# Another tile order in the last block of the first projection of a decoder layer

**Profile.** How to read it: one execution, slowest core, us unless ns; L and a number is a source line. 1 busy time by engine, 2 the same in 40 slices (tenths; PEclk the granted TensorE clock), 3 DMA queues, 4 the chain that set the end, 5 groups by cost and what they waited for, 6 DMA issues and landing times.

```text
span 395.6 us, 4533 instructions; the slowest of 8 cores (381.0 to 395.6 us)
## 1 busy us (share of the span) xinstructions
PE 292.4 (74%) x1531; PEld 179.6 (45%) x1531; DVE 237.6 (60%) x554; ACT 147.7 (37%) x370; POOL 107.5 (27%) x109
## 2 busy tenths in 40 slices
PE   5979997799979999999671777519746075466554
PEld 1656763646756668678541422215222042222222
DVE  2689883965898713358759444694346953444342
ACT  3433224273955615012553332333233242222233
POOL 2000001404497100003860734306322053231000
PEclk9989999956987859999966759968965576555556
DMA  7999999999970396898999999999999999999991
GB/s 204 354 336 312 326 338 303 308 311 327 331 274 2 98 370 145 256 323 281 296 326 343 340 346 341 342 340 340 311 335 338 347 337 345 335 334 331 326 317 41
DMA packets 22491, 117.82 MB, mean 298 GB/s; under 512 B 3522, under 2 KB 3522, under 8 KB 12994
## 3 DMA queue, kind: packets, MB, share of 16 engines
q0 software_dynamic: 9504, 67.11, 50.5%
q1 hardware_dynamic: 12818, 50.35, 39.2%
q10 hardware_dynamic: 146, 0.07, 0.1%
HBM read 117.26 MB, written 0.26 MB: 297 GB/s over the span
## 4 chain that ended last, share of the span: by engine, by line
DMA 37%; PE 33%; DVE 15%; ACT 5%; POOL 5%; issue 4%; POOLq 0%; SPq 0%; DVEq 0%; ACTq 0%
DMA ring<-in_experts,expert 17%; DMA ring<-in_experts,half_row 8%; DMA ring_more<-in_experts,expert 7%; PE bank L1552 5%; PE bank L1209 3%; DMA wv_raw<-in_w_v 3%; PE bank L1211 3%; PE bank L1210 3%; PE bank L1407 2%; POOL taps L508 2%; PE bank L1394 2%; DMA x<-in_x 2%; DVE ada_early L818 2%; PE bank L1378 2%; PE bank L1276 2%
## 5 line engine op out<-in xcount | busy, mean ns | idle before, releaser
L1552 PE MATMUL bank<-ring,diag 128*64 128x256 f32 x352 | 68.8, 532 | 51.9 <-ACT diag L792 51.0
L1178 DVE CUSTOM_DVE_ANT_0 dot_junk<-ring,h_tok 128x1024 f32<-128x1024 f32 x44 | 53.4, 1226 | 57.9 <-DMA ring<-in_experts,expert 56.0
L561 POOL DMA_INDIRECT ring<-in_experts,expert x42 | 45.8, 1090 | 109.4 <-PE bank L1552 58.2
L1552 PEld LDWEIGHTS bank<-ring,diag 128*64 128x64 f32 x352 | 35.4, 186 | 88.2 <-issue 85.5
L1552 PE MATMUL bank<-ring_more,diag 128*64 128x256 f32 x160 | 34.0, 552 | 28.3 <-ACT diag L792 28.3
L788 ACT ACTIVATE gelu<-dots 128x1 f32<-128x1 f32 x64 | 12.8, 200 | 91.4 <-DVE dots L1178 91.4
L1178 DVE CUSTOM_DVE_ANT_0 dot_junk<-ring_more,h_tok 128x1024 f32<-128x1024 f32 x20 | 24.3, 1224 | 28.4 <-DMA ring_more<-in_experts,expert 28.2
L1552 PEld LDWEIGHTS bank<-ring_more,diag 128*64 128x64 f32 x160 | 16.4, 192 | 46.4 <-issue 45.2
L500 POOL TENSOR_TENSOR wv_lo<-wv_raw,wv_hi 128x512 fp32r<-128x512 f32 x8 | 13.2, 1661 | 69.8 <-DVE hs_lo L873 64.2
L561 POOL DMA_INDIRECT ring_more<-in_experts,expert x20 | 21.8, 1089 | 35.2 <-PE bank L1552 33.5
L792 ACT ACTIVATE diag<-half_sum,coef 128x64 f32<-128x64 f32 x64 | 22.3, 348 | 11.3 <-PE bank L1552 9.5
(11 more groups left out here) (290 smaller groups left out, 521.0 us busy)
## 6 DMA issues: line engine op xcount, KB each, us to landing
ada_raw<-in_ada SPq DMA_DIRECT2D x18, 512.0 KB, 11.9
wa_raw<-in_w_a SPq DMA_DIRECT2D x8, 896.0 KB, 10.1
ada_early<-in_ada SPq DMA_DIRECT2D x12, 512.0 KB, 14.5
wqo_raw<-in_w_qo SPq DMA_DIRECT2D x8, 512.0 KB, 10.9
wout<-in_wout SPq DMA_DIRECT2D x4, 1024.0 KB, 12.3
wq<-in_wq SPq DMA_DIRECT2D x4, 1024.0 KB, 10.2
wg<-in_g SPq DMA_DIRECT2D x4, 1024.0 KB
ada_wide<-in_ada SPq DMA_DIRECT2D x3, 1024.0 KB, 10.3
```

The source lines that it names most:

```text
L561: pool.indirect_dma_start(out=ring_slot(n), out_offset=None, in_=experts, in_offset=bass.IndirectOffsetOnAxis(ap=expert[:, pair, k:k + 1], ...
L1178: V.tensor_tensor_reduce(out=dot_junk[:, n % 2, :], in0=ring_slot(n)[:, 0:D], in1=h2_tok[:, :], scale=1.0, scalar=0.0, op0=ALU.mult, op1=A ...
L1552: ins = mm(y_bank[k][below(half), 0:D // 4], diag[:, n % 2, :], v[:, c], start=(n == 0), stop=(n == SLOTS - 1))
```

**Timings so far.**

| | before |
|---|---|
| median of 3 runs, us | 397.95 (394.17 to 398.31) |
| profiled execution: its own time, us | 397.44 |
| profiled execution: span of the slowest core, us | 395.6 |
| spans of the 8 cores, us | 381.0 to 395.6 |
| PE / DVE / ACT / POOL busy, us | 292.4 / 237.6 / 147.7 / 107.5 |
| chain that ended last, shares | DMA 37%, PE 33%, DVE 15%, ACT 5%, POOL 5% |

**Task.**

```
z = (rmsnorm(x) * (1 + sc1) + sh1) @ w_in + b_in
mq, mk, mv, mo, mi, mf, aq, ak, av, iq, ik, iw = split(z)
mq, mk = silu(causal_conv(mq, mk))                    # 4 taps
hm = mlstm(mq, mk, mv, mi, mf)                        # 4 heads of 128
# sparse attention: an index score picks 128 keys for each query
score = sum_h iw[t, h] * relu(iq[t, h] . ik[s])       # 8 heads of 64
ha = attention(aq, ak, av over the top keys of score) # 8 heads of 64
x = x + g1 * (concat(norm(hm) * sigmoid(mo), norm(ha)) @ w_out)
out = rmsnorm(x + g2 * peer(h2))                      # 128 experts gathered for each token
```

**Change tried.** In the last of the 8 blocks the six tiles leave the common loop. Their order becomes: IA and MISC, the transposes of the queries, key tile 0, the transposes of MISC, key tile 1, index products 0 and 1, key tile 2, index products 2 and 3, key tile 3, and then the first block of the mLSTM's own queries. ScalarE takes IA out ahead of MISC, each as soon as it is complete, and does all four relus before it takes the key tiles out. The last count of `a_done` comes with key tile 3.

```diff
--- before.py
+++ after.py
@@ -641,19 +641,23 @@
 
             act.wait_ge(S("qa_done"), 1)
             A(qa_tok[:, :], bank[0][:, :], ACT.Copy).then_inc(S("tok_out"), 1)
-            act.wait_ge(S("a_done"), KB)
+            act.wait_ge(S("qa_done"), 2)
+            A(ia[:, :], bank[1][:, :], ACT.Identity, bias=cols[:, C_IA:C_IA + 1]).then_inc(S("a_out"), 1)
+            act.wait_ge(S("qa_done"), 3)
             A(zmisc[:, :], bank[6][:, :], ACT.Identity, bias=cols[:, C_MISC:C_MISC + 1]).then_inc(S("a_out"), 1)
-            A(ia[:, :], bank[1][:, :], ACT.Identity, bias=cols[:, C_IA:C_IA + 1]).then_inc(S("a_out"), 1)
 
             def keys_out(c):
                 A(zk[:, c, :], k_bank[c][:, :], ACT.Identity, bias=cols[:, C_MK + c:C_MK + c + 1]).then_inc(S("zk_ready"), 1)
 
             act.wait_ge(S("misc_tr"), 1)
             A(misc[:, :, :], bank[6][:, :].rearrange("p (j e) -> p j e", j=NT), ACT.Copy).then_inc(S("misc"), 1)
-            for p in range(PAIRS):
-                idx_relu(p)
-                keys_out(p)
-            act.wait_ge(S("a_out"), 1)
+            idx_relu(0)
+            idx_relu(1)
+            idx_relu(2)
+            idx_relu(3)
+            act.wait_ge(S("a_done"), KB)
+            for c in range(M_HEADS):
+                keys_out(c)
             conv_taps(0)
             own.did(A(rows[:, ROW_W, :], zmisc[MI:MI + 4, :], ACT.Copy))
             own.did(A(rows[:, ROW_L, :], zmisc[MF:MF + 4, :], ACT.Copy))
@@ -1260,13 +1264,10 @@
                     ins.then_inc(S("qa_done"), 1)
                 pe.wait_ge(S("h_low"), kb + 1)
                 pe.wait_ge(S("wa_low"), kb + 1)
+                if last:
+                    break
                 for n, (b, c) in enumerate([(bank[1], IA), (bank[6], MISC)] + [(k_bank[c], MK + c * P) for c in range(M_HEADS)]):
                     ins = three(b[:, :], hi(c), lo(c), hs_hi[:, kb, :], hs_lo[:, kb, :], first, last)
-                    if last and n == 2:
-                        pe.wait_ge(S("tok_out"), 1)
-                        for j in range(NT):
-                            t = tr(bank[0][:, j * P:(j + 1) * P], qa_tok[:, j * P:(j + 1) * P], ident[:, :])
-                        t.then_inc(S("tok_tr"), 1)
                 ins.then_inc(S("a_done"), 1)
 
             def index_product(p):
@@ -1310,15 +1311,32 @@
                 if kb < KB - 1:
                     ins.then_inc(S("v_used"), 1)
 
-            own_queries(0)
-            pe.wait_ge(S("a_out"), 1)
+            def last_tile(b, c, ready=None):
+
+                ins = three(b[:, :], hi(c), lo(c), hs_hi[:, KB - 1, :], hs_lo[:, KB - 1, :], False, True)
+                if ready is not None:
+                    ins.then_inc(S(ready), 1)
+
+            last_tile(bank[1], IA, "qa_done")
+            last_tile(bank[6], MISC, "qa_done")
+            pe.wait_ge(S("tok_out"), 1)
+            for j in range(NT):
+                t = tr(bank[0][:, j * P:(j + 1) * P], qa_tok[:, j * P:(j + 1) * P], ident[:, :])
+            t.then_inc(S("tok_tr"), 1)
+            last_tile(k_bank[0], MK)
+            pe.wait_ge(S("a_out"), 2)
             for j in range(NT):
                 ins = tr(bank[6][:, j * P:(j + 1) * P], zmisc[:, j * P:(j + 1) * P], ident[:, :])
             ins.then_inc(S("misc_tr"), 1)
+            last_tile(k_bank[1], MK + P)
             pe.wait_ge(S("qa_ready"), 1)
-            pe.wait_ge(S("a_out"), 2)
-            for p in range(PAIRS):
-                index_product(p)
+            index_product(0)
+            index_product(1)
+            last_tile(k_bank[2], MK + 2 * P)
+            index_product(2)
+            index_product(3)
+            last_tile(k_bank[3], MK + 3 * P, "a_done")
+            own_queries(0)
             pe.wait_ge(S("zk_ready"), 1)
             own_gates(0)
             for kb in (1, 2):
```

**Outcome.** Change in run time: +1.7%.

The changed kernel took 404.79 us (median of 4 runs, 403.26 to 406.42), the kernel before 398.13 us beside it (394.17 to 398.46). The ratio is 1.0168, with a 95% interval of 1.009 to 1.0246: slower by 6.7 us, where 401.0 was forecast and 404.5 was the upper bound.

What follows compares the result with a forecast made beforehand. The prediction took VectorE and TensorE to bound the kernel in turn around the change. Moved work of 6 x 0.43 + 1.91 = 4.5 us, partly regained through the clock, left about 3 us of loss: 401.0 us, range 397.5 to 404.5.

Steps and rivals of the forecast that it cites:

- Earlier transposes gain nothing: Ahead of the index products: transposes some 2 us earlier gain nothing, as VectorE still writes qa at about 77.5 us.
- The sum of 4.5 us for the moved work at half clock: Behind qa on TensorE: six key-tile matmuls at 0.43 us plus own queries at 1.91 us add 4.5 us.
- The discount from 4.5 to 3 us: Clock rising in 92 to 104 us, if at the same moment, halves added work to 2.2 us; about 3 us expected.
- the way to no loss: Index products: TensorE's other rhythm leaves the clock high, 16 us at half clock shrink to some 12, about 396 us.
- The late loads have enough slack: Loads waiting for the last key tile start some 9 us later, but their first consumers had more slack than that.
- The relus first gain nothing: Relus ahead of key evictions on ScalarE: no gain, as VectorE waits after them anyway.
- Delay passes on to the end: Delay ahead of the half-sum matmul and first value product passes on through the long stretch ending in routing and gathers.

**Why the prediction was wrong: the right work, with a discount that never came.**

**The main cause.** Two key tiles and the first own queries moved from ahead of the wait for `qa` (the attention queries, which VectorE writes and the index products read), where TensorE had time to spare, to the path behind it, and ran there at half clock. On the slowest core they had cost nothing there: TensorE's idle time in front of the first index product grew from 0.99 to 3.37 us when they left. On the slowest cores the stretch from the first index product to the half-sum matmul (the one that adds the halves of the score) grew from 13.3 to 18.9 us. With that work put back ahead of `qa`, which brings the early loads and the old order of relus and evictions back with it, the kernel took 394.51 us beside 394.55 for the kernel before. Where the clock comes in shows in four kernels, each with its ratio to the kernel before:

- work behind `qa`, TensorE idle ahead of it (the change): 1.0168;
- work behind `qa`, 12 useless matmuls in the idle time: 0.9984 (392.32 us), the clock kept on seven of eight cores;
- work ahead of `qa`, idle: 1.0006;
- work ahead of `qa`, 4 useless matmuls in the idle time: 0.9804 (388.84 us), the clock kept on all eight.

So the moved work costs 1.6% with the wait left idle and 1.8% with it filled, where each of the four ratios is uncertain by 0.5 to 0.8%. In the profiles its stretch is longer by 5.6 us at half clock and by 3.3 us at full clock (11.1 against 7.8 us on the slowest cores; 0.8 of the 3.3 us is a wait for the late eviction of the first key tile). The means of the filled profiles differ by 2.8 us in all, less than 1.8% of the time, and nothing tried says which of the two is nearer.

**Earlier transposes gain nothing: right.** They started 1.0 us earlier (71.41 us against 72.42), not 2. VectorE wrote `qa` at 76.48 us, as before (76.79), straight after its sums of the conditioning weights; TensorE waited 3.37 us for it.

**The sum of 4.5 us for the moved work at half clock: right for that work, a little short for the stretch.** The key tiles measured 3.02 us where the forecast had 2.6, the own queries 1.74 where it had 1.91, 4.76 together. Another 0.8 us came from the index products. Some 0.5 us of it is the clock (an estimate): it fell 0.3 us after their start, where on the slowest core before it had fallen 0.8 us after it. The rest is not explained.

**The discount from 4.5 to 3 us, because "part comes back" when the clock rises at the same moment as before: this step failed.** It took the clock's rise as a moment in time, but the rise moved with the work. Before, the clock rose 1.7 to 4.6 us after the half-sum matmul started (the five cores at half clock, where it started at 87.5 to 90.8 us). After the change it rose 1.9 to 4.5 us after it (all cores), although it then started at 93.5 to 97.0 us on cores 1 to 7. Over the profiles of all eight kernels 41 cores were at half clock when that matmul started, and all rose 1.5 to 4.8 us later, behind the start of the value products. So on seven of eight cores everything added ahead of the value products was paid at half clock, and the low stretch grew from 13.7 or 17.1 us to 20.5 or 23.9. Nothing came back: the stretch of the slowest core grew by 5.6 us, not 3. Without the discount the sum, 4.5 to 5.6 us, would have given about 403 us, inside the range of 397.5 to 404.5; the measured 404.79 us lies above it.

**The clock was read on one core.** In the kernel before three of eight cores kept the full clock up to the half-sum matmul, with stretches of 7.7 and 7.8 us; after the change none did. The mean over the cores grew by 7.3 us, more than on the slowest ones. The forecast named the clock as the way to no loss (some 396 us), if TensorE's other rhythm left it high. That rhythm did the opposite, since taking work out of the time ahead of `qa` makes the idle time there longer; with this idle time filled the clock did stay high, and the ratio of 0.9984 would be 397.5 us on the scale of the forecast, which is an estimate.

**The late loads have enough slack: right.** They started 10 us later and DMA was 39% busy in 82 to 92 us. With the loads started at 77 us and all else as changed the kernel took 401.61 us beside 394.55 for the kernel before, a ratio of 1.0214: no recovery.

**The relus first gain nothing: right.** Done alone in the kernel before, that order costs 2.1 us (397.56 beside 395.42), since the first eviction is then 3.01 us late for TensorE. In the changed kernel the own queries hide that wait on the seven cores at half clock.

**Delay passes on to the end: right, and it grew.** Of 9.3 us more in the mean span, 7.7 were there at the half-sum matmul. The time from there to the end was 302.6 us before and 304.1 after. With the loads early it was 303.1, with the own queries ahead of `qa` 302.1, in one profile each. The cause of these 1.5 us stays open.

**What to carry to other kernels.**

Work that nothing waits for soon belongs ahead of a wait that is there anyway. To interleave it with the work that the wait gates puts it on the path, unless TensorE would have to wait there too. Before you discount added matmuls by a clock that "rises again", look at which work it rises with, and on every core: here the added work was paid in full at half clock, because the clock rose only behind the start of the value products, and these moved back with everything ahead of them. An idle time of 1.2 us ahead of a stretch of narrow matmuls was worth closing even with useless work: 4 extra matmuls took the kernel with the work ahead of `qa` from 1.0006 to 0.9804 of the kernel before.

**What the runs showed of the hardware.**

A full busy share did not bring the clock back. In the changed kernel TensorE was busy for 10.00 of 10.00 us in 82 to 92 us, at a granted clock of 0.50 (1.2 GHz). The Trainium skill, in "TensorE: Matmul & The Clock Gate", Part 1, says that "the default state is throttled, and activity releases the throttle". The trace agrees as to the value products: on the slowest core they started at 97.17 us, and the clock rose at 98.0. Before them the engine had been full, and the clock low, with index products over 64 rows, own queries of 68 columns, gates of 256 columns and two key tiles of three matmuls over 128 rows by 512 columns. The half-sum matmul and the value products are as wide as the key tiles, but no narrow matmuls stand between them. The value products and key tiles also differ from the other matmuls in type (`fp32r` in place of plain `fp32` in the kernel's text). Which of these differences counts was not tried.

Once high, the clock held through the same narrow matmuls. With the idle time filled it was 1.00 up to the half-sum matmul on seven of eight cores in the changed kernel, and on all eight in the kernel with the work ahead of `qa`. What TensorE did just before went with it. Over the profiles of all eight kernels, cores with at most 0.7 us of idle time right before the first index product mostly kept 1.00 to the half-sum matmul (19 of 21). The two others lost it at 83.4 and 83.8 us, at or behind a later idle time of 2.4 and 1.4 us. Of the 21 cores with 0.9 to 1.2 us, 4 kept it; of the 22 with 1.8 us or more, none did.

A slow spell can spare a later one. On cores 6 and 7 of the kernel before the clock was low from 68.9 to 72.3 us, so that TensorE came late to the wait for `qa` and had no idle time there. It then kept the full clock, and these two cores had the shortest spans, 381.0 and 385.1 us. Only a part of that is the stretch: core 1 had the same stretch without the slow spell, and a span of 386.6 us.
